# Expert weights in transfers of 2 MB with 16 KB runs instead of two of 1 MB with 8 KB runs

**Profile.** The page is one execution under the profiler, slowest core; times in us unless marked ns, Lnnn a source line. Parts: engine busy times, 40 slices in busy tenths (PEclk is TensorE's granted clock), DMA queues, the critical chain, the costliest instruction groups (busy, mean ns, idle before and its releaser), DMA issues.

```text
span 1211.8 us, 15696 instructions
## 1 busy us (share of the span) xinstructions
PE 1114.9 (92%) x5815; PEld 510.7 (42%) x5816; DVE 425.3 (35%) x1011; ACT 161.8 (13%) x317; POOL 90.6 (7%) x124
## 2 busy tenths in 40 slices
PE   7999999999999989899998989898989898989895
PEld 5777777663433323233323232323333333333332
DVE  2899997542221212122221212121212222222122
ACT  3211146230101000000000000001010000000002
POOL 3555210120000000000000000000000000000000
PEclk8999999999999999999999999999999999999998
DMA  9983422569999999999999999999999999999993
GB/s 277 309 265 137 159 97 104 209 225 391 422 421 422 420 422 421 422 421 421 421 422 422 421 422 421 423 422 422 422 422 421 422 422 422 422 422 422 421 422 138
DMA packets 84689, 440.39 MB, mean 363 GB/s; under 512 B 7974, under 2 KB 30758, under 8 KB 35738
## 3 DMA queue, kind: packets, MB, share of 16 engines
q1 hardware_dynamic: 83482, 437.08, 89.2%
q0 software_dynamic: 1024, 2.77, 0.8%
q10 hardware_dynamic: 144, 0.00, 0.0%
HBM read 438.24 MB, written 2.43 MB: 364 GB/s over the span
## 4 chain that ended last, share of the span: by engine, by line
PE 69%; DMA 28%; DVE 1%; issue 1%; SPq 1%; ACT 1%; DVEq 0%
PE ps L1094 26%; DMA ring<-in_w_gate 25%; PE ps L886 13%; PE ps L1154 11%; PE ps L1184 5%; PE ps L1073 3%; PE ps L965 3%; PE ps L988 2%; DMA ring<-in_w_down 2%; PE ps L854 2%; DMA ring<-in_w_in 1%; PE ps L1086 1%; PE ps L956 1%; PE ps L1188 1%; PE ps L1075 1%
## 5 line engine op out<-in xcount | busy, mean ns | idle before, releaser
L1094 PE MATMUL ps<-ring,ws 128*64 128x512 f32 x2032 | 459.6, 596 | 50.3 <-DMA ring<-in_w_up 27.3
L1094 PEld LDWEIGHTS ps<-ring,ws 128*64 128x64 f32 x2032 | 139.1, 137 | 338.9 <-issue 239.3
L1154 PE MATMUL ps<-ring,ws 128*64 128x512 f32 x992 | 224.2, 595 | 10.6 <-DMA ring<-in_w_down 10.6
L886 PE MATMUL ps<-ws,ring 128*128 128x288 f32 x640 | 159.2, 411 | 2.7 <-DMA ring<-in_w_in 2.7
L886 PEld LDWEIGHTS ps<-ws,ring 128*128 128x128 f32 x640 | 123.2, 193 | 37.2 <-DMA ring<-in_w_in 2.9
L1154 PEld LDWEIGHTS ps<-ring,ws 128*64 128x64 f32 x992 | 67.7, 137 | 134.3 <-issue 108.7
L1626 DVE TENSOR_TENSOR acc<-ps,acc 128x1024 f32<-128x1024 f32 x32 | 39.2, 1225 | 216.5 <-PE ps L1184 216.5
L1603 DVE TENSOR_SCALAR ws<-ps 128x512 f32<-128x512 f32 x32 | 22.1, 691 | 203.5 <-PE ps L1094 203.5
L1422 DVE SCALAR_TENSOR_TENSOR ps<-ws,par,ps 128x256 f32<-128x256 f32 x232 | 91.8, 481 | 0.2 <-DVE ps L1422 0.2
L1608 DVE TENSOR_SCALAR ws<-ps 128x512 f32<-128x512 f32 x32 | 22.1, 691 | 161.1 <-PE ps L1094 161.1
L788 ACT COPY ws<-ps 64x512 f32<-64x512 f32 x64 | 37.1, 579 | 270.0 <-PE ps L1154 269.6
(11 more groups left out here) (214 smaller groups left out, 677.1 us busy)
## 6 DMA issues: line engine op xcount, KB each, us to landing
ring<-in_w_up SPq DMA_DIRECT2D x128, 1024.0 KB, 22.6
ring<-in_w_gate SPq DMA_DIRECT2D x126, 1024.0 KB, 22.5
ring<-in_w_down SPq DMA_DIRECT2D x124, 1024.0 KB, 22.5
ring<-in_w_in SPq DMA_DIRECT2D x20, 1024.0 KB, 11.9
ring<-in_w_conf_pw SPq DMA_DIRECT2D x4, 1024.0 KB, 6.2
ring<-in_w_out SPq DMA_DIRECT2D x4, 1024.0 KB, 6.2
ws<-in_w_gate SPq DMA_DIRECT2D x2, 1024.0 KB, 14.9
ws<-in_w_down SPq DMA_DIRECT2D x2, 1024.0 KB, 9.0
```

Of the source, the lines that this page charges most:

```text
L886: ins = nc.tensor.matmul(z[:, 0:T], w[:, k, i * P:(i + 1) * P], hn[:, k, :], start=(k == 0), stop=(k == NT - 1))
L1094: ins = nc.tensor.matmul(ps[h * CAP:(h + 1) * CAP, bk + q // 2, :], x_e[:, KQ * (q % 2) + t, b, :], w[:, t, h * 512:(h + 1) * 512], start= ...
L1154: ins = nc.tensor.matmul(ps[h * CAP:(h + 1) * CAP, bk, :], hid_t[:, b, k % KQ, k // KQ, :], w[:, h * 512:(h + 1) * 512], start=False, stop ...
```

**Old kernel.**

| | before |
|---|---|
| median of 3 runs | 1214.92 us (1211.57 to 1215.27) |
| profiled execution, own time | 1213.63 us |
| its span | 1211.8 us |
| TensorE matmul busy | 1114.9 us (92%) |
| VectorE, ScalarE busy | 425.3 us (35%), 161.8 us (13%) |
| HBM read | 438.24 MB |
| queue of SyncE's weight transfers | 437.08 MB in 83,482 packets, 89.2% of 16 engines' span |
| chain of waits, by engine | TensorE 69%, DMA 28% |

**Computes.**

```python
def moe(x, w_router, b_router, w_gate, b_gate, w_up, b_up, w_down, b_down):
    xf = x.reshape(-1, d)
    logits = (xf @ w_router) + b_router
    vals, idx = lax.top_k(logits, TOP_K)                    # 4 of 32
    probs = jax.nn.softmax(vals, axis=-1)
    combine = jnp.einsum('nk,nke->ne', probs, jax.nn.one_hot(idx, N_EXPERTS))
    out = 0
    for e in range(N_EXPERTS):
        g = jnp.minimum(xf @ w_gate[e] + b_gate[e], SWIGLU_LIMIT)
        u = jnp.clip(xf @ w_up[e] + b_up[e], -SWIGLU_LIMIT, SWIGLU_LIMIT)
        hdn = (u + 1.0) * (g * jax.nn.sigmoid(SWIGLU_ALPHA * g))
        out = out + combine[:, e:e + 1] * (hdn @ w_down[e] + b_down[e])
    return out

h = x + m @ w_out                                           # m: the mixer's merged branches
y = h + moe(rmsnorm(h, g_ffn), ...)
```

**Change tried.** Each expert chunk that goes to the ring is issued as one transfer of 128 runs of 16 KB, where it was two of 128 runs of 8 KB (the first and the second half of each partition's 16 KB). A slot's semaphore so grows by 16 for each expert chunk, while the mixer's chunks still come as two transfers and add 32; the counts that TensorE waits for are worked out accordingly. The mixer's transfers, the chunks that go to other buffers, and the last chunk with its two semaphores stay as they are.

```diff
         def landed_by(m0, e=0):
 
-            return 32 * ((MIX_CHUNKS + m0) // SLOTS + 1) + 32 * e
+            n = MIX_CHUNKS + m0
+            in_mixer = (MIX_CHUNKS - 1 - n % SLOTS) // SLOTS + 1
+            return 32 * in_mixer + 16 * (n // SLOTS + 1 - in_mixer) + 16 * e
...
                     else:
                         sp.wait_ge(used, m - SLOTS + 1)
-                    for h in range(2):
-                        dst = ring[:, slot, h * HALF:(h + 1) * HALF]
-                        if kind == "gu":
-                            src = (w_gate, w_up)[q // 2][e, q % 2, :, h * HALF:(h + 1) * HALF]
-                        else:
-                            src = w_down[e, q, :, h * HALF:(h + 1) * HALF]
-                        sp.dma_start(dst, src).then_inc(landed[slot], 16)
+                    src = (w_gate, w_up)[q // 2][e, q % 2] if kind == "gu" else w_down[e, q]
+                    sp.dma_start(ring[:, slot, :], src).then_inc(landed[slot], 16)
...
                 def fills_from(m0, n, e=0):
-                    short = [16 if m0 + q >= N_CHUNKS and slot_of(m0 + q) == slot_of(N_CHUNKS - 1) else 0 for q in range(n)]
-                    return [landed_by(m0 + q, e) - short[q] for q in range(n)]
+                    return [landed_by(m0 + q, e) for q in range(n)]
...
                 last_rows = [ring[:, slots[1], t * D:(t + 1) * D] for t in range(4)]
-                pe.wait_ge(landed[slots[1]], fills[1] - 16)
+                pe.wait_ge(landed[slots[1]], fills[1])
                 down_rows(1, 4, last_rows[0:2], BK_X)
```

**Effect.** Faster: a run takes 1.1% less time than it did.

| | before | after |
|---|---|---|
| median | 1214.18 us (4 runs, 1211.57 to 1215.27) | 1200.47 us (4 runs, 1198.32 to 1200.52) |
| ratio of after to before | | 0.9891, 95% interval 0.9879 to 0.9903 |
| span of the profiled execution | 1211.8 us | 1198.7 us |
| packets of SyncE's queue | 83,482 | 56,410 |

The kernel is 13.7 us faster. The page of the kernel after: busy time by engine, then the rate by 40 slices of the span, the packets, and SyncE's queue.

What follows compares the result with a forecast made beforehand. The prediction took the weight stream to bound the kernel from about 300 to 1186 us. A fixed packet cost gave at most 22 us; half, 11 us, was taken off, for 1204 us, range 1191 to 1217.

Steps and rivals of the forecast that it cites:

- The weight stream bounds the expert part from about 300 us: From about 300 to 1186 us the weight stream was to set the pace, at DMA share 1.01 and 421 to 422 GB/s.
- Only a fixed cost per packet or per transfer can count: In the weight stream, bytes and TensorE's waits stay and issues are no limit; a fixed engine cost remains, 22 us at most.
- The size of the fixed cost: In the DMA engines, 16 ns fixed per packet, from a line through 8 KB (310.6 ns) and 1 KB (52.7 ns) packets.
- Half of the bound: Over the 886 us stream, 11 us taken from at most 22 us, since long packets might hide the fixed part.
- The other side: In the weight stream, engines collide more on 16 KB runs: rate falls 1%, 9 us, to 1224 us; slower had 0.12.

**Why the prediction was right, and where its sizes were off.**

The main cause: each data packet (one contiguous run on one partition) costs its DMA engine about 9.5 ns beyond the time for its bytes, and the change halves the packets of a stream that sets the pace of the kernel. A chunk of 2 MB puts eight packets of 16 KB on each of 16 engines in place of sixteen of 8 KB. A pair of experts, twelve chunks, comes round in 58.73 us in place of 59.64 us, so a chunk in 4.894 us in place of 4.970 us. Over the 886 us from 300 to 1186 us that the stream ran before, 1.5% is 13.5 us; the median fell by 13.7 us, from 1214.18 to 1200.47 us.

- **The weight stream bounds the expert part from about 300 us: right for the end of the kernel, too early by some 120 us.** With the DMA share at 1.01 before and after, the rate rose from 421-422 to 427-429 GB/s, and TensorE's waits for chunks fell from 60.6 to 48.7 us. But from 280 to 420 us TensorE was busy 138.35 of 140 us in both kernels and waited for no transfer. There the gain did not show at once; it showed later, as the engines stayed full.
- **Only a fixed cost per packet or per transfer can count: right, and it is the packet.** The prediction left open which. With one transfer a chunk whose halves go to two places in SBUF, so that the runs are 8 KB again, the kernel took 1213.49 us, beside 1213.14 us of the kernel before: fewer completions and issues alone gain nothing that can be measured (ratio 0.9998, 0.9989 to 1.0008).
- **The size of the fixed cost: 16 ns was too high.** The prediction drew a line through the 8 KB runs (422 GB/s) and the stretch from 60 to 80 us, in which the mixer's weights w_in come in runs of 1 KB (311 GB/s). Two direct steps give less. With two transfers a chunk in runs of 4 KB the kernel took 1239.44 us and a pair 61.44 us, in place of 59.64 us with 8 KB: 9.4 ns for each packet more. From 8 to 16 KB it is 9.6 ns. The stretch from 60 to 80 us was the wrong point, as its parts in the kernel before show (windows below the list): from 70 to 75 us transfers from another queue run between (141 of its packets, 31.5% of the engines' time), and after 78 us the queue runs dry. In the clean parts the 1 KB runs move 348 GB/s, 47.1 ns a packet, and the prediction's own line through that point and the 8 KB runs gives 9.4 ns. So runs from 1 KB to 16 KB fit one fixed cost.
- **Half of the bound: luck.** The half stood for long packets hiding part of the fixed time. No run shows that longer packets hide more of it: the time added is 9.4 and 9.6 ns at the two steps. With 9.4 ns in place of 16 ns the bound would have been 13.4 us in place of 22 us, and the measured 13.7 us is about all of it. A bound 1.6 times too high was halved for a reason that did not hold, and 11 us came near, 2.7 us short.
- **The other side, engines that collide on long runs and slow the stream: not seen.** The rate rose in every window from 300 us on. Something else than run length can slow the stream far more: with 16 KB runs in two transfers of 64 partitions each, it fell to 218 GB/s (300 to 400 us) and the kernel took 1598.25 us or more. Why is open.

The kernel before, in the stretch that the prediction took as one:

```profile
60.00:70.00 10.00, 10.00 (x42) 7.80 (x42) 9.18 (x24) 1.28 (x4) 9.40 (x11) 1.00 1.10 348
70.00:75.00 5.00, 5.00 (x22) 3.95 (x21) 5.00 (x14) 0.46 (x2) 0.28 (x2) 1.00 1.09 250
75.00:78.00 3.00, 3.00 (x14) 2.32 (x13) 3.00 (x9) 0.41 (x1) 0.00 (x0) 1.00 1.10 349
```

What the bytes alone take follows from the same numbers: 4.894 us less 8 x 9.5 ns is 4.818 us for 2,097,152 bytes, 435 GB/s, an estimate. The Trainium skill, page "DMA: Bandwidth & Descriptors", section "Where 436 GB/s comes from", puts the limit of the ports into SBUF at 435.2 GB/s. The runs here agree, once the packets' own time is taken off. The same page of the Trainium skill, section "Why small descriptors are slow (HBM only)", has a fixed overhead of some 3 cycles for a packet. At the 850 MHz that it gives for the fabric that is 3.5 ns, an estimate from the page. The 9.5 ns measured here for a packet in a full stream is more, so here the measurement decides.

Whether the 9.5 ns lie with the read, the write or the handling of a packet stays open. In the run with one transfer and 8 KB runs the source was one piece of 16 KB for each partition and only the destination was parted, and it cost as much as two separate reads (59.65 us a pair beside 59.64).

**What to carry to other kernels.**

Where a weight stream keeps the DMA share at 1 and the consumer waits for it, count packets: about 9.5 ns on an engine for each, 3% of an 8 KB packet's 311 ns and 1.5% of a 16 KB packet's 612 ns. So a longer contiguous run on each partition pays, but less each time: from 16 to 32 KB it would be 0.8%, an estimate from these numbers that no run here shows. Joining two transfers of 1 MB without lengthening the runs paid nothing here (ratio 0.9998). To predict such a change, take the fixed cost from two steady stretches with one run length each, or from a test that changes only the run length. A window with other transfers in it, as that of 311 GB/s, misleads: split it first, and use the part at 348 GB/s.

**What was not expected of the hardware.**

The cost of a packet is the same to 0.2 ns between 4 and 8 KB and between 8 and 16 KB, although packets overlap on an engine (share 1.01 to 1.03). Splitting a transfer by halves of the partitions cost far more than any run length tried: 218 GB/s from 300 to 400 us, where one transfer over 128 partitions moved 427 GB/s in the same window, and still 408 GB/s late in the kernel. The Trainium skill, page "DMA: Bandwidth & Descriptors", section "Rules for kernel authors", advises against two transfers to disjoint partition halves, as they serialize. The run agrees with the advice. Why the rate fell to half and then rose was not isolated.
